# Projection of a streaming encoder layer: heads transposed in pairs, and the latent queries' transposes at another place

## The chip, the cores and the metric

The kernel runs on one core of a Trainium2 chip. The metric is the device time of one execution in microseconds (us). The engines are called as in the profile: PE (TensorE, its weight loads apart as PEld), DVE (VectorE), ACT (ScalarE), POOL (GpSimd) and SP, which issues most DMAs. Each engine runs its own instructions in order, and they wait for one another by semaphores.

## The reference, cut to what matters

One layer is applied to 2048 new prompt rows and to 32 sample rows with a cache of 512. Every row is normed and multiplied by one wide matrix; its columns are split, the latent queries go through a second small product, and parts of the heads are rotated by position:

```python
h = rms_norm(x, attn_norm)
q_lat, kv_lat, kr_raw, qb_raw, kb_raw, vb_raw, iq_raw, ik_raw, iw = split(h @ w_in)      # 2024 columns
qa = (rms_norm(q_lat, q_a_norm) @ w_q_b).reshape(b, l, 8, 64 + 32)   # latent-attention queries
qa_nope, qa_rope = qa[..., :64], rope(qa[..., 64:], pos)
qB = partial_rope(qb_raw.reshape(b, l, 8, 64), pos, 16)              # sparse-attention queries
iq = partial_rope(iq_raw.reshape(b, l, 8, 64), pos, 16)              # index queries
```

Dense attention reads qa, an indexer scores keys with iq, sparse attention reads qB; an output product, a gated feed-forward net and norms follow. All of it is computed; the change touches how the three kinds of queries (qa, qB, iq) are transposed, stored and read back.

## The kernel before, in words

The stages run one after the other: `project` (this change), `keys_and_sample` (keys and values of all rows, and the whole attention of the 32 sample rows), `attend_prompt`, `mix_out` and `ffn`. The first stage hands its queries on in the DRAM array `qT` (row tile, kind, head width, half, head, 128 rows): kind 0 is qB, 1 is iq, 2 is qa, each head transposed so that its width lies on the partitions.

`project` handles 17 row tiles of 128 rows (0 to 16; tile 16, LAST, holds the sample rows). For tile i, `z_products(i)` on PE multiplies the row tile, split in two parts xt_hi and xt_lo, by the split weights: three products for each of 8 k blocks (`split_products`, lines 95 to 97), in four column chunks CH of 512, 512, 512 and 488, one PSUM bank each (zp). ACT evicts each chunk (L269) as z. DVE norms and rotates z into zr (L434 to L440, and the helper `rotate`, L408 to L413).

What comes after zr is done an iteration later, in four further PSUM banks (pb). Ahead of the last chunk of z_products(i), PE turns the normed latent of tile i-1 (`turn_latent`, L346, bank step B_QL); behind that chunk `post(i-1)` runs: two products with w_q_b (L354, steps B_QA0 and B_QA1, evicted by ACT to qa), then 16 transposes, one for each 64-wide head of qB and iq (L361, steps B_QB0, B_QB1, B_IQ0, B_IQ1; each transpose takes 128 columns of zr, of which the first 64 result rows are used), then, when DVE has rotated qa into qar (`rotate_qa`, L453 and `rotate`), 8 transposes of 96-wide heads of qar (L366, steps B_T0, B_T1). ACT evicts each step (`take_fill`, L295), and SP stores six pieces in a row tile (`store_q`, L201).

The order on the engines around the joint between two iterations is written out by hand:

- PE: chunk 3 of z_products(i), post(i-1), z_products(i+1), whose start waits for xt_hi and xt_lo of tile i+1.
- ACT, `take_z(i)` and then the loop body: evictions of the chunks (ahead of chunk 2 the square of the next x, L251; ahead of chunk 3 the latent), sums of squares, B_QA0, then xt_hi of tile i+1 (`cut`, L245), B_QA1, and the other steps of post(i-1).
- DVE, `body(i)`: means, `rotate_qa(i-1)`, xt_lo of tile i+1 (`cut`, L397), `z_rows(i)`.
- SP: `load(i+1)` (L194, L195), `store_q(i-1)`, `store_z(i)` (L212 to L216).

`free` (PE) makes a step wait until the step before in its bank is evicted. NB = 9 is the number of steps in a tile, by which s_tr (steps made) and s_ev (steps evicted) are counted. In `keys_and_sample`, POOL loads the sample's queries from qT (L594 to L607), and PE uses them in `sample_piece`.

Of the kernel before, what the change touches and what calls it, by code (L numbers as in the profile page):

```python
# [29 lines left out]
P = 128  # L30
# [93 lines left out]
def project(nc, io, scr):  # L124

    with ExitStack() as ctx:
# [19 lines left out]
        turned = [qt[:, a, :, :] for a in range(2)]  # L146
        turned += [stage[k][:, a * 512:(a + 1) * 512].rearrange("p (h q) -> p h q", h=4) for k in (2, 3) for a in range(2)]
        zp = [m.ps(f"zp{c}") for c in range(4)]
# [11 lines left out]
        s_qr = m.sem("qa_rotated")  # L160
        s_zst, s_qst = m.sem("zr_stored"), [m.sem(f"q_stored{n}") for n in range(6)]
        block = ctx.enter_context(nc.Block())
        N_CONST = 6
        CH = [(0, 512), (512, 1024), (1024, 1536), (1536, NCOL)]

        B_QL, B_QA0, B_QA1, B_QB0, B_QB1, B_IQ0, B_IQ1, B_T0, B_T1 = range(9)
        NB = 9
        BANK = {B_QL: 0, B_QA0: 1, B_QA1: 2, B_QB0: 3, B_QB1: 0, B_IQ0: 3, B_IQ1: 0, B_T0: 1, B_T1: 2}
        ZST = 9 * 16

        @block.sync
        def _(sp):
            def load_w(k):
                if k >= S:
                    sp.wait_ge(s_wlo, k - S + 1)
                sp.dma_start(stage[k % S][:, :], io["w_in"][k * P:(k + 1) * P, :]).then_inc(s_w[k % S], 16)

            sp.dma_start(g_attn[:, :], io["g_attn"]).then_inc(s_gain, 16)
            load_w(0)
            sp.dma_start(xt[:, :, :], io["xT"][0, :, :, :]).then_inc(s_xt, 16)  # L180
            sp.dma_start(x[:, :], io["x"][0:P, :]).then_inc(s_x, 16)
            for k in range(1, KD):
                load_w(k)
            for src, dst in ((io["g_q"], g_q[:, :]), (io["g_kv"], g_kv[:, :]),
                             (io["rope16"], rope16[:, :, :, :]), (io["rope32"], rope32[:, :, :, :]),
                             (io["ident"], ident[:, :]),
                             (io["w_q_b"].rearrange("(k p) n -> p k n", p=P), wqb[:, :, :])):
                sp.dma_start(dst, src).then_inc(s_const, 16)

            def load(i):  # L190
                sp.wait_ge(s_sq, i)
                sp.wait_ge(s_hi, i)
                sp.wait_ge(s_lo, i)
                sp.dma_start(xt[:, :, :], io["xT"][i, :, :, :]).then_inc(s_xt, 16)  # L194
                sp.dma_start(x[:, :], io["x"][ts(i, P), :]).then_inc(s_x, 16)  # L195

            def store_q(i):
                for n, bank in enumerate((B_QB0, B_QB1, B_IQ0, B_IQ1, B_T0, B_T1)):
                    sp.wait_ge(s_ev, (i + 1) * NB + bank + 1)
                    rows = QK if bank >= B_T0 else DH  # L200
                    sp.dma_start(scr["qT"][i, n // 2, 0:rows, n % 2, :, :], turned[n][0:rows, :, :]).then_inc(s_qst[n], 16)  # L201

            def store_z(i):
                sp.wait_ge(s_zr, i + 1)
                if isinstance(i, int) and i == LAST:
                    r, k = slice(0, NEW), slice(LASTK * P, TK * P)
                    o, dst, n = "s_", r, NEW
                else:
                    o, dst, k, n = "p_", ts(i, P), ts(i, P), P
                for name, c, w in (("latent", C_KV, KVL), ("krope", C_KR, ROPE), ("k", C_KB, NKV * DH),  # L210
                                   ("v", C_VB, NKV * DH), ("ik", C_IK, DI)):
                    sp.dma_start(io[o + name][dst, :], zr[0:n, c:c + w]).then_inc(s_zst, 16)  # L212
                sp.dma_start(scr["krow"][k, 0:R_KB], zr[:, C_KV:C_KV + R_KB]).then_inc(s_zst, 16)
                sp.dma_start(scr["kbv"][k, :], zr[:, C_KB:C_IQ]).then_inc(s_zst, 16)
                sp.dma_start(scr["ik"][k, :], zr[:, C_IK:C_IW]).then_inc(s_zst, 16)
                sp.dma_start(scr["iw"][i, :, :], zr[:, C_IW:NCOL]).then_inc(s_zst, 16)  # L216

            load(1)
            store_z(0)
            with sp.Fori(1, LAST) as i:  # L220
                load(i + 1)
                store_q(i - 1)
                store_z(i)
            store_q(LAST - 1)
            store_z(LAST)
            store_q(LAST)
            sp.wait_ge(s_zst, T * ZST)
            for n in range(6):
                sp.wait_ge(s_qst[n], (T + 1) * 16)

# [5 lines left out]
        def _(act):  # L236

            act.sem_inc(s_ev, NB)
            for n in range(6):
                act.sem_inc(s_qst[n], 16)  # L240
            def cut(i):
# [15 lines left out]
            def take_z(i, steady=False):  # L257
# [21 lines left out]
            def take_fill(i, b):  # L279
# [3 lines left out]
                if b == B_QL:  # L283
                    out, src = qlt[:, :, :], src[:, 0:QL]
                elif b in (B_QA0, B_QA1):
                    h = 4 * (b - B_QA0)
                    out, src = qa[:, h:h + 4, :], src[:, 0:4 * QK]
                else:
                    rows = QK if b >= B_T0 else DH
                    n = b - B_QB0  # L290
                    out, src = turned[n][0:rows, :, :], src[0:rows, :]
                    act.wait_ge(s_qst[n], (i + 1) * 16)
                if b in (B_QA0, B_QL):
# [3 lines left out]
            def post(i, b0):  # L297
                for b in range(b0, NB):
                    take_fill(i, b)
# [11 lines left out]
            act.wait_ge(s_wlo, KD)  # L311
            with act.Fori(1, LAST) as i:
                take_z(i, steady=True)
# [3 lines left out]
            take_z(LAST)  # L317
            post(LAST - 1, B_QA0)
            take_fill(LAST, B_QL)
            post(LAST, B_QA0)  # L320

        @block.tensor
        def _(pe):
            def z_products(i):
                pe.wait_ge(s_hi, i + 1)
                pe.wait_ge(s_lo, i + 1)
                for c, (a, b) in enumerate(CH):
                    if c == len(CH) - 1 and not (isinstance(i, int) and i == 0):
                        turn_latent(i - 1)
# [11 lines left out]
            def turn_latent(i):  # L341

                pe.wait_ge(s_zr, i + 1)
                free(i, B_QL, B_IQ1)
                for k in range(3):
# [3 lines left out]
            def post(i):  # L349
                pe.wait_ge(s_ev, (i + 1) * NB + B_QL + 1)  # L350
                for n, b in enumerate((B_QA0, B_QA1)):
# [4 lines left out]
                    mm.then_inc(s_tr, 1)  # L356
                for b, frm, c in ((B_QB0, B_IQ0, C_QB), (B_QB1, B_QL, C_QB + 4 * DH), (B_IQ0, B_QB0, C_IQ), (B_IQ1, B_QB1, C_IQ + 4 * DI)):
                    free(i, b, frm)
                    for h in range(4):

                        mm = pe.transpose(pb[BANK[b]][:, h * P:(h + 1) * P], zr[:, c + h * DH:c + h * DH + P], ident[:, :])  # L361
                    mm.then_inc(s_tr, 1)
                pe.wait_ge(s_qr, i + 2)
# [19 lines left out]
            pe.wait_ge(s_const, 16 * N_CONST)  # L383
            with pe.Fori(1, T) as i:
                z_products(i)
                post(i - 1)
            turn_latent(LAST)
            post(LAST)

        @block.vector  # L390
# [109 lines left out]
def keys_and_sample(nc, io, scr, kv):  # L500
# [7 lines left out]
    with ExitStack() as ctx:  # L508
# [49 lines left out]
        def _(sp):  # L558
# [20 lines left out]
            for g in range(G):  # L579
                sp.wait_ge(s_obt, g + 1)  # L580
                for h in range(4):
                    a = HA * VA + (4 * g + h) * DH
                    sp.dma_start(scr["o"][LAST * P:LAST * P + NEW, a:a + DH], out_b[h * NEW:(h + 1) * NEW, g, :]).then_inc(s_store, 16)
            sp.wait_ge(s_store, 16 * (5 + 4 * G))
# [3 lines left out]
        def _(pool):  # L588
# [17 lines left out]
            for g in range(G):  # L606
                pool.dma_start(qb[g * DH:(g + 1) * DH, :, :], scr["qT"][LAST, 0, 0:DH, g, :, 0:NEW]).then_inc(in_qb, 16)  # L607
            pool.dma_start(vb[:, 0:last, :], blocks(io["c_v"][old, :])).then_inc(in_vb, 16)
# [4 lines left out]
        def _(pe):  # L613
# [49 lines left out]
            def sample_piece(j):  # L663
# [54 lines left out]
                if j == 12:  # L718
                    pe.wait_ge(in_qb, 32)
                    pe.wait_ge(s_oat, 1)  # L720
# [795 lines left out]
def attend_prompt(nc, io, scr, kv):  # L1516
# [12 lines left out]
    with ExitStack() as ctx:  # L1529
# [118 lines left out]
        def _(pe):  # L1648
# [5 lines left out]
            def product(n, h, c):  # L1654
# [8 lines left out]
                for a in range(a0, a0 + w0, 512):  # L1663
# [4 lines left out]
                    else:  # L1668
                        k = h - HA
                        mm = stacked(to, qb_hi[:, k, :], qb_lo[:, k, :], kv["KB"][:, k // (HB // NKV), a:a + w])  # L1670
                mm.then_inc(t_fill.sem, 1)
# [39 lines left out]
            def index_unit(n, q):  # L1711
# [4 lines left out]
                t_relu.wait(pe, n, q)  # L1716
                h = q // t.U
                stacked(p_i[:, 0:w], qi_hi[:, h, :], qi_lo[:, h, :], kv["KB"][:, NKV, a:a + w]).then_inc(t_ifill.sem, 1)
# [409 lines left out]
```

## Time and profile before

| what | value |
|---|---|
| median of 3 runs | 4021.95 us (4019.14 to 4025.28) |
| span of the profiled execution | 4030.5 us |
| PE busy | 3675.7 us, 91% of the span |
| DVE, ACT, POOL busy | 2164.7, 1674.0, 1382.2 us |
| loop of the projection | about 60 to 530 us of the span |

The profile is one execution; its span is the time from the first to the last instruction. PE is busy in 91% of it, but busy is not bound: in every stage the reader has to ask which wait ends last. A row of a timeline has the start and the length in us, the engine, line and operation, what is written from what, how many were merged, and in brackets how long the engine was idle before and what ended that.

### The profile page before, as it was taken

Reading aid. Unit: us, or ns where it says so; the run is one execution under the profiler, and the core shown is the slowest. Engines: PE = TensorE matmul, PEld = TensorE weight load, DVE = VectorE, ACT = ScalarE, POOL = GpSimd, SP = SyncE. Lnnn points to the kernel's source line nnn. Section 1 sums busy time; section 2 is a strip of 40 time slices with the busy share of each in tenths; the row PEclk is TensorE's granted clock in tenths of the full one; section 3 lists DMA queues with packets and bytes.
Section 4 is the critical chain, followed back from the end, with each engine's and each line's share of the span. In section 5 each row is a group of like instructions: output and inputs, shape, how many; then the busy total and the mean of one; then the engine's idle time right before and its main releaser. Section 6 shows DMA issues by size and latency. Waiting matters only on the chain. (4 is left out here: it accounts for less than half of the span.)

```text
span 4030.5 us, 57699 instructions
## 1 busy us (share of the span) xinstructions
PE 3675.7 (91%) x20367; PEld 2824.8 (70%) x20367; DVE 2164.7 (54%) x4098; ACT 1674.0 (42%) x3126; POOL 1382.2 (34%) x894
## 2 busy tenths in 40 slices
PE   7999978787888888899888898999999999999998
PEld 6777744555565555666566776888788788889986
DVE  4222237499998889999994433441344044224411
ACT  4333322455666666676655222331332133223311
POOL 0000010455565555665300001444444444443332
PEclk9999989689999999999999999999999999999999
DMA  4232231201000000000000654334434243433321
GB/s 166 80 90 88 77 94 46 53 28 34 27 21 21 21 21 17 18 10 18 11 16 23 229 205 149 94 100 145 119 94 144 96 122 95 156 110 94 83 105 59
DMA packets 325589, 320.24 MB, mean 79 GB/s; under 512 B 44576, under 2 KB 261424, under 8 KB 325344
## 3 DMA queue, kind: packets, MB, share of 16 engines
q1 hardware_dynamic: 310576, 265.30, 22.3%
q0 software_dynamic: 7488, 25.87, 1.8%
q10 hardware_dynamic: 7344, 26.74, 1.6%
q8 instruction: 103, 1.69, 0.2%
q14 instruction: 78, 0.64, 0.1%
HBM read 247.66 MB, written 70.19 MB: 79 GB/s over the span
## 5 line engine op out<-in xcount | busy, mean ns | idle before, releaser
L1948 DVE TENSOR_SCALAR_CACHE_REDUCE at_hit<-at_score,at_su 128x384 bf16<-128x384 f32 (+13 forms) x406 | 599.6, 1477 | 5.1
L1394 DVE TENSOR_TENSOR ff_a_lo<-ff_prod,ff_a_hi 128x512 f32 (+1 forms) x110 | 410.7, 3734 | 170.8 <-ACT ff_a_hi L1346 170.8
L1249 POOL TENSOR_TENSOR fh_w_lo<-fh_stage,fh_w_hi 128x2048 fp32r<-128x2048 f32 x67 | 309.2, 4615 | 463.6 <-ACT fh_w_hi L1332 463.6
L1680 PE MATMUL at_p_t<-at_ident,at_prob 128*128 128x128 f32 x2176 | 334.6, 290 | 145.5 <-ACT at_prob L1760 144.7
L1249 POOL TENSOR_TENSOR ff_w_lo<-fh_stage,ff_w_hi 128x2048 fp32r<-128x2048 f32 (+1 forms) x68 | 296.2, 4356 | 431.8 <-ACT ff_w_hi L1332 412.8
L1760 ACT ACTIVATE at_prob<-at_prob,at_st 128x1024 f32<-128x1024 f32 (+7 forms) x384 | 342.9, 896 | 170.1 <-DVE at_st L1917 169.8
L1680 PEld LDWEIGHTS at_p_t<-at_ident,at_prob 128*128 128x128 f32 x2176 | 250.7, 145 | 226.1 <-ACT at_prob L1760 195.1
L1857 POOL TENSOR_TENSOR at_rel<-at_rel,at_iws 128x512 f32<-128x512 f32 (+3 forms) x304 | 284.0, 934 | 340.3 <-ACT at_rel L1782 262.9
L1775 ACT ACTIVATE at_probt<-at_p_t 128x512 f32<-128x512 f32 (+3 forms) x640 | 313.9, 533 | 165.9 <-PE at_p_t L1680 162.5
L1342 ACT ACTIVATE ff_prod<-ff_bank 128x512 f32<-128x512 f32 (+1 forms) x110 | 57.0, 518 | 646.2 <-PE ff_bank L97 646.1
L95 PE MATMUL ff_bank<-fh_h_hi,fh_w_hi 128*128 128x512 f32 (+1 forms) x880 | 309.8, 352 | 10.5 <-DVEq L1381 6.9
L1863 POOL TENSOR_TENSOR at_score<-at_rel,at_score 128x512 f32<-128x512 f32 (+3 forms) x266 | 303.4, 1141 | 20.8
L96 PE MATMUL ff_bank<-fh_h_lo,fh_w_hi 128*128 128x512 f32 (+1 forms) x880 | 310.4, 353 | 0.0
L96 PE MATMUL ff_bank<-fh_h_lo,ff_w_hi 128*128 128x512 f32 (+1 forms) x880 | 309.8, 352 | 0.0
L97 PE MATMUL ff_bank<-fh_h_hi,fh_w_lo 128*128 128x512 f32 (+1 forms) x880 | 309.7, 352 | 0.0
L97 PE MATMUL ff_bank<-fh_h_hi,ff_w_lo 128*128 128x512 f32 (+1 forms) x880 | 309.1, 351 | 0.0
L1667 PE MATMUL at_p_s<-kv_KA,at_qa 96*128 96x512 f32 (+3 forms) x640 | 297.0, 583 | 13.2 <-DMA at_prob<-in_causal_bias 9.0
L95 PE MATMUL ff_bank<-fh_h_hi,ff_w_hi 128*128 128x512 f32 (+1 forms) x880 | 308.6, 351 | 0.0
L1408 DVE TENSOR_TENSOR ff_x<-ff_bank,ff_x 128x512 f32<-128x512 f32 (+1 forms) x34 | 23.2, 691 | 472.1 <-PE ff_bank L97 472.0
L1392 DVE TENSOR_TENSOR ff_prod<-ff_bank,ff_prod 128x512 f32<-128x512 f32 (+1 forms) x110 | 64.8, 589 | 355.1 <-ACT ff_prod L1342 355.1
L95 PE MATMUL pj_zp<-pj_w_hi,pj_xt_hi 128*128 128x512 f32 (+1 forms) x544 | 218.4, 402 | 27.0 <-DVE pj_w_lo L474 16.3
L1332 ACT ACTIVATE fh_w_hi<-fh_stage 128x2048 fp32r<-128x2048 f32 x67 | 128.0, 1910 | 231.6 <-PE ff_bank L97 231.6
(313 smaller groups left out, 8052.2 us busy)
## 6 DMA issues: line engine op xcount, KB each, us to landing
fh_stage<-in_w_gate SPq DMA_DIRECT2D x86, 512.0 KB, 3.9
fh_stage<-in_w_up SPq DMA_DIRECT2D x86, 512.0 KB, 5.1
fh_stage<-in_w_down SPq DMA_DIRECT2D x40, 1024.0 KB, 5.1
pj_xt<-in_xT SPq DMA_DIRECT2D x17, 512.0 KB, 3.4
pj_x<-in_x SPq DMA_DIRECT2D x17, 512.0 KB, 4.2
mx_o<-scr_o SPq DMA_DIRECT2D x17, 512.0 KB, 7.1
mx_x<-in_x SPq DMA_DIRECT2D x17, 512.0 KB, 3.6
scr_x<-mx_x ACTq DMA_DIRECT2D x17, 512.0 KB, 8.0
```

Of the source, the lines that this page charges most:

```text
L95: pe.matmul(out, lhs[0], rhs[0], start=start, stop=False)
L96: pe.matmul(out, lhs[0], rhs[1], start=False, stop=False)
L97: return pe.matmul(out, lhs[1], rhs[0], start=False, stop=stop)
L1249: pool.tensor_tensor(w_lo[a][:, 0:w], stage[a][:, 0:w], w_hi[a][:, 0:w].bitcast(F32), ALU.subtract).then_inc(s_wlo, 1)
L1394: dve.tensor_tensor(a_lo[:, ds(2 * q + a, 1), to], prod[b][:, 0:gr.Nh].unsqueeze(1), a_hi[:, ds(2 * q + a, 1), to].bitcast(F32), ALU.subtr ...
L1667: mm = pe.matmul(to, qa[:, h, :], kv["KA"][:, h, a:a + w], start=True, stop=True)
L1680: mm = pe.transpose(p_t[t_turn.at(n, f) % 2][:, b * P:(b + 1) * P], prob[h % 2][:, a + b * P:a + (b + 1) * P], ident[:, :])
L1760: act.activation(to, to, ACT.Exp, bias=negm[:, h:h + 1], scale=-1.0, accum_out=rsum2[:, c, h:h + 1]).then_inc(t_exp.sem, 1)
L1775: act.activation(probt[a][:, 0:w, :], p_t[a][:, 0:w * P], ACT.Copy).then_inc(t_pt.sem, 1)
L1857: pool.tensor_tensor(r, r, iws[:, h:h + 1].broadcast_to([P, w]), ALU.mult).then_inc(t_wtd.sem, 1)
L1863: pool.tensor_tensor(to, r, base, ALU.add).then_inc(t_acc.sem, 1)
L1948: step(dve.tensor_scalar(h_, s_, cand.bitcast(F32), 0.0, ALU.is_ge, ALU.add, cnt))
```

## The change

Heads of qB and iq are transposed in pairs: one 128-column transpose holds two 64-wide heads, an even one in the partitions 0 to 63 and an odd one in 64 to 127, so 8 transposes take the place of 16 and steps B_QB, B_IQ the place of four. Each eviction has all 128 partitions, and each step is stored with two DMAs, one for each half of the partitions, so the heads lie in qT in another order (even ones, then odd ones); readers pick them by `stored(h)` or by other slices. The transposes of qar leave `post` and become `turn_qa(i-2)`, which PE runs in z_products(i) behind the first column chunk; ACT evicts them there too, and SP stores them in `store_qa(i-2)` behind the loads. Iteration 1 is written out ahead of the loop, and the last turns and stores stand behind it. NB is now 7. The vector engine's program in `project` is unchanged. In `keys_and_sample` POOL loads qB of the sample with four DMAs in place of two.

```diff
+def stored(h):
+
+    return h % 2 * 4 + h // 2
...
-        B_QL, B_QA0, B_QA1, B_QB0, B_QB1, B_IQ0, B_IQ1, B_T0, B_T1 = range(9)
-        NB = 9
-        BANK = {B_QL: 0, B_QA0: 1, B_QA1: 2, B_QB0: 3, B_QB1: 0, B_IQ0: 3, B_IQ1: 0, B_T0: 1, B_T1: 2}
+        B_QL, B_QA0, B_QA1, B_QB, B_IQ, B_T0, B_T1 = range(7)
+        NB = 7
+        BANK = {B_QL: 0, B_QA0: 1, B_QA1: 2, B_QB: 3, B_IQ: 0, B_T0: 1, B_T1: 2}
...
             def store_q(i):
-                for n, bank in enumerate((B_QB0, B_QB1, B_IQ0, B_IQ1, B_T0, B_T1)):
+                for n, bank in enumerate((B_QB, B_IQ)):
                     sp.wait_ge(s_ev, (i + 1) * NB + bank + 1)
-                    rows = QK if bank >= B_T0 else DH
-                    sp.dma_start(scr["qT"][i, n // 2, 0:rows, n % 2, :, :], turned[n][0:rows, :, :]).then_inc(s_qst[n], 16)
+                    for odd in range(2):
+                        sp.dma_start(scr["qT"][i, n, 0:DH, odd, :, :], turned[n][odd * DH:(odd + 1) * DH, :, :]).then_inc(s_qst[n], 16)
+
+            def store_qa(i):
+                for n, bank in enumerate((B_T0, B_T1)):
+                    sp.wait_ge(s_ev, (i + 1) * NB + bank + 1)
+                    sp.dma_start(scr["qT"][i, 2, 0:QK, n, :, :], turned[2 + n][0:QK, :, :]).then_inc(s_qst[2 + n], 16)
...
-            with sp.Fori(1, LAST) as i:
+            load(2)
+            store_q(0)
+            store_z(1)
+            with sp.Fori(2, LAST) as i:
                 load(i + 1)
+                store_qa(i - 2)
                 store_q(i - 1)
                 store_z(i)
+            store_qa(LAST - 2)
             store_q(LAST - 1)
             store_z(LAST)
+            store_qa(LAST - 1)
             store_q(LAST)
+            store_qa(LAST)
...
                 for c, (a, b) in enumerate(CH):
+                    if c == 1 and not (isinstance(i, int) and i < 2):
+                        take_fill(i - 2, B_T0)
+                        take_fill(i - 2, B_T1)
...
                 for c, (a, b) in enumerate(CH):
+                    if c == 1 and not (isinstance(i, int) and i < 2):
+                        turn_qa(i - 2)
...
-                for b, frm, c in ((B_QB0, B_IQ0, C_QB), (B_QB1, B_QL, C_QB + 4 * DH), (B_IQ0, B_QB0, C_IQ), (B_IQ1, B_QB1, C_IQ + 4 * DI)):
+                for b, frm, c in ((B_QB, B_QB, C_QB), (B_IQ, B_QL, C_IQ)):
                     free(i, b, frm)
-                    for h in range(4):
-
-                        mm = pe.transpose(pb[BANK[b]][:, h * P:(h + 1) * P], zr[:, c + h * DH:c + h * DH + P], ident[:, :])
+                    for pair in range(4):
+                        mm = pe.transpose(pb[BANK[b]][:, pair * P:(pair + 1) * P], zr[:, c + pair * P:c + (pair + 1) * P], ident[:, :])
                     mm.then_inc(s_tr, 1)
+
+            def turn_qa(i):
                 pe.wait_ge(s_qr, i + 2)
                 for n, b in enumerate((B_T0, B_T1)):
                     for h in range(4):
...
-            with pe.Fori(1, T) as i:
+            z_products(1)
+            post(0)
+            with pe.Fori(2, T) as i:
                 z_products(i)
                 post(i - 1)
+            turn_qa(LAST - 1)
             turn_latent(LAST)
             post(LAST)
+            turn_qa(LAST)
...
             for g in range(G):
-                pool.dma_start(qb[g * DH:(g + 1) * DH, :, :], scr["qT"][LAST, 0, 0:DH, g, :, 0:NEW]).then_inc(in_qb, 16)
+                for odd in range(2):
+                    pool.dma_start(qb[g * DH:(g + 1) * DH, 2 * odd:2 * odd + 2, :],
+                                   scr["qT"][LAST, 0, 0:DH, odd, 2 * g:2 * g + 2, 0:NEW]).then_inc(in_qb, 16)
...
-                        mm = stacked(to, qb_hi[:, k, :], qb_lo[:, k, :], kv["KB"][:, k // (HB // NKV), a:a + w])
+                        at = stored(k)
+                        mm = stacked(to, qb_hi[:, at, :], qb_lo[:, at, :], kv["KB"][:, k // (HB // NKV), a:a + w])
```

## Rows read from the trace of the kernel before

**Rows 1.** The profile's first line.
```profile
span 4030.5 us, 57699 instructions
```

**Rows 2.** Windows view: stretch, length, busy of PE, PEld, DVE, ACT, POOL, clock, DMA.
```profile
120.00:300.00 180.00, 175.62 (x802) 136.94 (x801) 49.46 (x222) 65.00 (x132) 0.00 (x0) 1.00 0.28 85
```

**Rows 3.** Timeline of one joint, and of PE's restart four iterations later.
```profile
288.61 1.04 PE L361 MATMUL pj_pb<-pj_ident,pj_zr 128*128 128x128 f32 x8
...
288.81 0.49 ACT L295 ACTIVATE pj_qa<-pj_pb 128x384 f32<-128x384 f32 x1 [0.25 <-PE pj_pb L354]
...
289.33 0.43 DVE L453 COPY pj_qar<-pj_qa 128x512 f32<-128x512 f32 x1 [1.96 <-ACT pj_qa L295]
...
291.13 1.23 DVE L397 TENSOR_TENSOR pj_xt_lo<-pj_xt,pj_xt_hi 128x1024 fp32r<-128x1024 f32 x1
...
291.15 1.08 PE L366 MATMUL pj_pb<-pj_ident,pj_qar 128*96 128x128 f32 x8
...
292.59 0.49 PE L95 MATMUL pj_zp<-pj_w_hi,pj_xt_hi 128*128 128x512 f32 x1 [0.36 <-DVE pj_xt_lo L397]
...
414.09 0.49 PE L95 MATMUL pj_zp<-pj_w_hi,pj_xt_hi 128*128 128x512 f32 x1 [0.36 <-DVE pj_xt_lo L397]
```

**Rows 4.** Lines view, shapes apart, PE, 60 to 530 us: busy, mean ns, idle before.
```profile
L95 PE MATMUL pj_zp<-pj_w_hi,pj_xt_hi 128*128 128x512 f32 x369 | 146.7, 398 | 5.5 <-DVE pj_xt_lo L397 5.5
...
L361 PE MATMUL pj_pb<-pj_ident,pj_zr 128*128 128x128 f32 x240 | 32.6, 279 | 4.9 <-ACT pj_qt L295 4.9
L366 PE MATMUL pj_pb<-pj_ident,pj_qar 128*96 128x128 f32 x120 | 16.2, 278 | 0.6
```

**Rows 5.** Timeline of PE where three transposes stand between z chunks.
```profile
309.00 0.40 PE L96 MATMUL pj_zp<-pj_w_lo,pj_xt_hi 128*128 128x512 f32 x1
309.24 0.40 PE L97 MATMUL pj_zp<-pj_w_hi,pj_xt_lo 128*128 128x512 f32 x1
309.47 0.49 PE L346 MATMUL pj_pb<-pj_ident,pj_zr 128*128 128x128 f32 x3
...
310.02 0.38 PE L96 MATMUL pj_zp<-pj_w_lo,pj_xt_hi 128*128 128x488 f32 x1
310.24 0.38 PE L97 MATMUL pj_zp<-pj_w_hi,pj_xt_lo 128*128 128x488 f32 x1
```

**Rows 6.** Timeline: square of the next x, the latent's eviction, the products it feeds.
```profile
307.45 1.06 ACT L251 ACTIVATE pj_squares<-pj_x 128x1024 bf16<-128x1024 f32 x1 [2.69 <-DMA pj_x<-in_x]
...
310.25 0.48 ACT L295 ACTIVATE pj_qlt<-pj_pb 128x384 f32<-128x384 f32 x1
314.91 3.63 PEld L354 LDWEIGHTS pj_pb<-pj_wqb,pj_qlt 128*128 128x128 f32 x12
```

**Rows 7.** DMA view: stores of 96-row pieces, count, size, median us to landing.
```profile
scr_qT<-pj_stage SPq DMA_DIRECT2D x34, 192.0 KB, 2.4
```

**Rows 8.** The sample's group B queries: ns min/median/max, first and last start us.
```profile
L723 PE MATMUL kt_p_s<-kt_kb_t,kt_qb x4: 189/431/693, 672.7 to 673.7; 64*128 64x512 f32 x2, 64*128 64x32 f32 x2
...
L607 POOL DMA_DIRECT2D kt_qb<-scr_qT x2: 637/638/639, 565.3 to 565.9; - x2
```

**Rows 9.** Timeline of PE at its two longest waits in the projection.
```profile
47.02 0.79 PE L95 MATMUL pj_zp<-pj_w_hi,pj_xt_hi 128*128 128x512 f32 x1 [5.22 <-DVE pj_xt_lo L397]
...
52.70 0.40 PE L96 MATMUL pj_zp<-pj_w_lo,pj_xt_hi 128*128 128x512 f32 x1
...
538.93 0.90 PE L346 MATMUL pj_pb<-pj_ident,pj_zr 128*128 128x128 f32 x3 [3.71 <-DVE pj_zr L413]
```

**Rows 10.** Windows view of the clock around these waits, columns as in rows 2.
```profile
45.50:46.50 1.00, 0.00 (x0) 0.00 (x0) 0.95 (x1) 1.00 (x3) 0.00 (x0) 0.66 0.00 0
...
537.00:538.00 1.00, 0.00 (x0) 0.00 (x0) 0.93 (x7) 0.00 (x0) 0.00 (x0) 0.67 0.93 303
```

**Rows 11.** Timeline of the last rotation of the loop, in the tail.
```profile
532.33 0.43 DVE L453 COPY pj_qar<-pj_qa 128x512 f32<-128x512 f32 x1 [1.96 <-ACT pj_qa L295]
...
534.12 0.62 DVE L434 SCALAR_TENSOR_TENSOR pj_zr<-pj_z,pj_stat,pj_g_q 128x384 f32<-128x384 f32 x1
```

More of the change, by code:

```diff
@@ L146, in project @@
         turned = [qt[:, a, :, :] for a in range(2)]
-        turned += [stage[k][:, a * 512:(a + 1) * 512].rearrange("p (h q) -> p h q", h=4) for k in (2, 3) for a in range(2)]
+        turned += [stage[2][:, a * 512:(a + 1) * 512].rearrange("p (h q) -> p h q", h=4) for a in range(2)]
         zp = [m.ps(f"zp{c}") for c in range(4)]
@@ L160, in project @@
         s_qr = m.sem("qa_rotated")
-        s_zst, s_qst = m.sem("zr_stored"), [m.sem(f"q_stored{n}") for n in range(6)]
+        s_zst, s_qst = m.sem("zr_stored"), [m.sem(f"q_stored{n}") for n in range(4)]
         block = ctx.enter_context(nc.Block())
@@ L164, in project @@
         CH = [(0, 512), (512, 1024), (1024, 1536), (1536, NCOL)]
-        B_QL, B_QA0, B_QA1, B_QB0, B_QB1, B_IQ0, B_IQ1, B_T0, B_T1 = range(9)
-        NB = 9
-        BANK = {B_QL: 0, B_QA0: 1, B_QA1: 2, B_QB0: 3, B_QB1: 0, B_IQ0: 3, B_IQ1: 0, B_T0: 1, B_T1: 2}
+        B_QL, B_QA0, B_QA1, B_QB, B_IQ, B_T0, B_T1 = range(7)
+        NB = 7
+        BANK = {B_QL: 0, B_QA0: 1, B_QA1: 2, B_QB: 3, B_IQ: 0, B_T0: 1, B_T1: 2}
+        QST = [32, 32, 16, 16]
         ZST = 9 * 16
@@ L219, in _ @@
             store_z(0)
-            with sp.Fori(1, LAST) as i:
+            load(2)
+            store_q(0)
+            store_z(1)
+            with sp.Fori(2, LAST) as i:
                 load(i + 1)
+                store_qa(i - 2)
                 store_q(i - 1)
                 store_z(i)
+            store_qa(LAST - 2)
             store_q(LAST - 1)
             store_z(LAST)
+            store_qa(LAST - 1)
             store_q(LAST)
+            store_qa(LAST)
             sp.wait_ge(s_zst, T * ZST)
-            for n in range(6):
-                sp.wait_ge(s_qst[n], (T + 1) * 16)
+            for n in range(4):
+                sp.wait_ge(s_qst[n], (T + 1) * QST[n])
         @block.gpsimd
@@ L238, in _ @@
             act.sem_inc(s_ev, NB)
-            for n in range(6):
-                act.sem_inc(s_qst[n], 16)
+            for n in range(4):
+                act.sem_inc(s_qst[n], QST[n])
             def cut(i):
@@ L288, in take_fill @@
                 else:
-                    rows = QK if b >= B_T0 else DH
-                    n = b - B_QB0
+                    rows = QK if b >= B_T0 else P
+                    n = b - B_QB
                     out, src = turned[n][0:rows, :, :], src[0:rows, :]
-                    act.wait_ge(s_qst[n], (i + 1) * 16)
+                    act.wait_ge(s_qst[n], (i + 1) * QST[n])
                 if b in (B_QA0, B_QL):
@@ L297, in post @@
             def post(i, b0):
-                for b in range(b0, NB):
+                for b in range(b0, B_T0):
                     take_fill(i, b)
@@ L311, in _ @@
             act.wait_ge(s_wlo, KD)
-            with act.Fori(1, LAST) as i:
+            take_z(1, steady=True)
+            cut(2)
+            post(0, B_QA1)
+            rstd(2)
+            with act.Fori(2, LAST) as i:
                 take_z(i, steady=True)
@@ L318, in _ @@
             post(LAST - 1, B_QA0)
+            take_fill(LAST - 1, B_T0)
+            take_fill(LAST - 1, B_T1)
             take_fill(LAST, B_QL)
             post(LAST, B_QA0)
+            take_fill(LAST, B_T0)
+            take_fill(LAST, B_T1)
         @block.tensor
@@ L343, in turn_latent @@
                 pe.wait_ge(s_zr, i + 1)
-                free(i, B_QL, B_IQ1)
+                free(i, B_QL, B_IQ)
                 for k in range(3):
@@ L582, in _ @@
                     a = HA * VA + (4 * g + h) * DH
-                    sp.dma_start(scr["o"][LAST * P:LAST * P + NEW, a:a + DH], out_b[h * NEW:(h + 1) * NEW, g, :]).then_inc(s_store, 16)
+                    at = (h % 2 * 2 + h // 2) * NEW
+                    sp.dma_start(scr["o"][LAST * P:LAST * P + NEW, a:a + DH], out_b[at:at + NEW, g, :]).then_inc(s_store, 16)
             sp.wait_ge(s_store, 16 * (5 + 4 * G))
@@ L594, in _ @@
             for g in range(G):
-                src = scr["qT"][LAST, 1, 0:DI, :, :, :].rearrange("d e h t -> d (e h) t")[:, g:HI:G, 0:NEW]
-                pool.dma_start(qi[:, 4 * g:4 * g + 4, :], src).then_inc(in_qi, 16)
+                pool.dma_start(qi[:, 4 * g:4 * g + 4, :], scr["qT"][LAST, 1, 0:DI, g, :, 0:NEW]).then_inc(in_qi, 16)
             for h in range(4):
@@ L718, in sample_piece @@
                 if j == 12:
-                    pe.wait_ge(in_qb, 32)
+                    pe.wait_ge(in_qb, 64)
                     pe.wait_ge(s_oat, 1)
@@ L1716, in index_unit @@
                 t_relu.wait(pe, n, q)
-                h = q // t.U
+                h = stored(q // t.U)
                 stacked(p_i[:, 0:w], qi_hi[:, h, :], qi_lo[:, h, :], kv["KB"][:, NKV, a:a + w]).then_inc(t_ifill.sem, 1)
```

## The prediction

> **What bounds the kernel now.** The change lies in the projection, so the stage comes first and the page's averages last. The span is 4030.5 us [rows 1]; the loop over 16 later row tiles fills about 60 to 530 us of it, with TensorE busy 175.6 of 180 us at a granted clock of 1.00 [rows 2]. That looks like a stage bound by TensorE, and the reader should not stop there. Two starts of the first z product, four iterations apart, give the period: (414.09 - 292.59) / 4 = 30.38 us [rows 3]. Both carry the same note: TensorE sat idle 0.36 us until VectorE had written xt_lo. The lines view says that it is so in every iteration: 5.5 us of idle in the 15 iterations, all of it put down to xt_lo [rows 4]. So the iteration is not closed by TensorE's amount of work. It is closed by a chain that leaves TensorE when the second half of the latent queries (QA1) is done and comes back with xt_lo.
>
> The joint between two iterations shows that chain [rows 3]. ScalarE evicts QA1 at 288.81; VectorE's rotation of the latent queries starts at 289.33; its xt_lo cut starts at 291.13 and takes 1.23 us, to 292.36; TensorE starts the next z products at 292.59. Beside it, TensorE turns 16 heads (from 288.61), waits, turns the 8 rotated latent heads (291.15 to 292.23), and then still waits. All 24 transposes lie in the shadow of the ScalarE and VectorE chain.
>
> **The change part by part.** (1) *Eight of 16 head transposes go.* They cost 32.6 us for 240, that is 1.09 us per eight and iteration [rows 4], but in the shadow: none of the chain's links reads what they write, and no line of VectorE's program is changed. The rotation still stands ahead of the xt_lo cut in VectorE's order, and the wait for QA1 ahead of both. So nothing is gained here; what is late next is what was late before. The 0.36 us of idle plus the time of the removed and moved transposes becomes idle: TensorE ends its eight transposes near 289.65 (288.61 + 1.04) and starts z at 292.59, so it will sit idle 2.94 us in each of the 15 joints of the loop, where it now sits idle for fractions of a microsecond at a time [rows 3].
>
> (2) *The turn of the latent queries is moved behind the first z chunk.* There it has no cover. z chunks are issued back to back, so each iteration gets longer by what eight transposes take in that stream. Bounds: at the other place where transposes already stand between chunks, three of them (turn of the normalised latent) stretch 309.24 to 310.02; two z steps there are 0.24 and 0.22, so three cost 0.32 us, 0.107 each and 0.85 for eight [rows 5]. At the other end, the eight with their last drain are busy 16.2 us in 15 iterations, 1.08 us each [rows 4]. I take 0.96, half way, since the drain is partly hidden by the next z product. The z products of 2 to 16 hold 15 such turns: 15 x 0.96 = 14.4 us (12.8 to 16.2). Its operands are there long before (the rotation of that tile is one iteration old), so it waits for nothing. The Trainium skill, page "TensorE: Matmul & The Clock Gate", section "Back-to-back issue gap", gives about 81 ns for each load and matmul pair of 128 columns: an estimate by it is 0.65 us for eight and 9.7 us for 15; the row here shows 0.107 us and decides.
>
> (3) *ScalarE's two evictions of the turned latent queries move behind the first z eviction.* Behind them on ScalarE stand the second z eviction, which waits for the second z chunk anyhow, and then the square of x, which today starts at 307.45, after ScalarE has waited 2.69 us for x [rows 6]. The two are over before either can start: 0 us. If that cover went, the price would be the same two evictions that the joint no longer has.
>
> (4) *SP's queue.* The store of the turned latent queries is now two DMAs behind the loads of the next x and ahead of the other stores. It waits for evictions that are already done when SP gets there. If its two transfers push x back by their whole 2.4 us (the median to landing of a store of 192 KB from pj_stage [rows 7]), the square of x starts at 309.9 instead of 307.45, and the eviction of the latent ahead of the QA products, behind a z eviction, ends about 2 us later than today. Those products start at 314.91 [rows 6], over 4 us after today's end of that eviction. Covered. The number of stores, six per iteration, and their sizes stay.
>
> (5) *Head, tail and readers.* In the tail the last rotation and turn follow each other as before; nothing on that chain is removed, so 0. On POOL's queue the group B queries of the sample come in four loads instead of two, 0.64 us of issue each, so 1.3 us later for what is queued behind; the products that read them start at 672.7, over 100 us after the issue [rows 8]. 0. The head order in the later stages changes addresses only. 0.
>
> (6) *The clock.* This is the unknown term. The trace of before has no joint with 2.94 us of idle. It has two larger waits of TensorE inside the projection, and in both the granted clock fell from 1.00 to 0.50. In the first, idle since 41.80 (47.02 less 5.22), the mean of 0.66 over 45.5 to 46.5 puts the fall at 45.82, 4.0 us after work stopped [rows 9, 10]. In the second, idle since 535.22, the 0.67 puts it at 537.34, 2.1 us after [rows 9, 10]. Idle of at most 0.36 us in the loop never brought a fall [rows 2 to 4]. 2.94 us lies between the shorter delay and the longer: by proportion (2.94 - 2.1) / (4.0 - 2.1) = 0.44 of the joints, 6.6 of 15. Price of one fall: from 47.02 to 52.70 thirteen z steps took 5.68 us [rows 9], against 13 x 0.24 = 3.1 us [rows 5], so 2.6 us lost, at a step of 0.44 for 0.24. A joint's fall comes after a shorter idle, partly before z restarts, so less of z runs slow: I take 1.8, between 1.0 and 2.6. 6.6 x 1.8 = 11.9 us; bounds 0 (no fall) and 15 x 2.6 = 39 us.
>
> Sum: 14.4 + 11.9 = 26.3 us. The profiled span, 4030.5, is 8.6 us over the median of the three runs, 4021.95 (4019.14 to 4025.28); the sum is a difference made on the profiled execution, and scaling it by their ratio changes it by 0.05 us. 4021.95 + 26.3 = 4048.
>
> **Rivals.** *No fall of the clock.* For it: the two falls were waits of 3.7 us and more [rows 9], longer than 2.94. Against: one came 2.1 us after work stopped. Then only the 14.4 us stay: 4036. *A fall in every joint.* The same row of 2.1 us, taken as the rule: 14.4 + 39 = 53, 4075. The Trainium skill, page "TensorE: Matmul & The Clock Gate", section "HAM oscillation — how this bites in real kernels", describes such a loop, where the wait between bursts brings the half clock back in each iteration; it speaks against this change, and the two falls here agree with it as far as they go.
>
> *Faster: the vector chain gets shorter when less runs beside it.* Place: VectorE from 289.33 to 292.36. If 16 transposes, four evictions and the stores beside it stretch it today, the smaller crowd lets xt_lo come sooner, and from 0.96 us sooner (before 291.4) the iteration wins. At the most TensorE goes from its eight transposes straight to z at 289.7: 2.9 less 0.96 is 1.9 us an iteration, 29 us in 15, 3993. Against: in the tail, where no z products follow, the same rotation takes 532.33 to 534.12, 1.79 us, as in the loop (289.33 to 291.13, 1.80) [rows 3, 11]. There is nothing to give back. *No change: the moved turn finds cover.* It would need a wait inside the z products that the 0.96 us fill. The views show none: TensorE's idle in the loop is all at the joint and between the transposes [rows 4]. 4022.
>
> **How the numbers follow.** Forecast, falls in some joints: 0.60, own range 4040 to 4058 (12.8 + 3 x 1.8 to 16.2 + 8 x 2.5). No fall: 0.20, 4035 to 4038. Fall in every joint: 0.07. No change: 0.07. Faster: 0.06. The first two hold 0.80, so the range runs from the lower bound without falls, less the 3 us by which the runs of before differ, to the forecast's upper end: 4032 to 4060. About 0.2%, 8 us, is what a measurement of this kernel can tell from no change. Slower by more: 0.60 + 0.20 + 0.07 = 0.87; within it 0.07; faster 0.06.
>
> **What would show it.** Right: the period of the first z product grows from 30.38 by about 1 us where the clock stays; the idle before it goes from 0.36 to near 2.9, still put down to xt_lo; VectorE's times in the joint stay; 0.50 in the clock's row in some iterations, right after the joint. Wrong: the idle before z stays under 1 us, or the first z product starts earlier after QA1 than 3.8 us (288.81 to 292.59).

## The result, and the profile after

| kernel | median us (lowest to highest, runs) | ratio to before, 95% interval |
|---|---|---|
| before | 4022.6 (4019.14 to 4025.28, 4) | |
| changed | 4073.09 (4059.98 to 4075.25, 4) | 1.0117 [1.0101, 1.0132] |

The change makes the kernel 50 us slower. The prediction had the direction and the causes, but its time, 4048, and its range, up to 4060, were too low.

The profile after is that of the fastest of the four runs, 4059.98 us. Its first line, and the lines view of TensorE from 60 to 550 us (group, count, busy us, mean ns, idle before):

```profile
span 4058.2 us, 57204 instructions
```

```profile
L95 PE MATMUL pj_zp<-pj_w_hi,pj_xt_hi 128*128 128x512 f32 x354 | 152.6, 431 | 46.5 <-DVE pj_xt_lo L433 46.5
```

The idle ahead of the first z product has grown from 5.5 us [rows 4] to 46.5, about 3.1 in each of the 15 joints, and it is still xt_lo that ends it. The timeline of one joint shows the chain of [rows 3], each step as long as it was:

```profile
102.27 4.03 PE L385 MATMUL pj_pb<-pj_wqb,pj_qlt 128*128 128x384 f32 x12
...
106.14 1.04 PE L391 MATMUL pj_pb<-pj_ident,pj_zr 128*128 128x128 f32 x8
...
106.34 0.49 ACT L316 ACTIVATE pj_qa<-pj_pb 128x384 f32<-128x384 f32 x1 [0.25 <-PE pj_pb L385]
...
106.86 0.43 DVE L489 COPY pj_qar<-pj_qa 128x512 f32<-128x512 f32 x1 [1.96 <-ACT pj_qa L316]
...
108.66 1.22 DVE L433 TENSOR_TENSOR pj_xt_lo<-pj_xt,pj_xt_hi 128x1024 fp32r<-128x1024 f32 x1
```

```profile
78.89 0.49 PE L95 MATMUL pj_zp<-pj_w_hi,pj_xt_hi 128*128 128x512 f32 x1 [2.95 <-DVE pj_xt_lo L433]
...
84.57 1.03 PE L398 MATMUL pj_pb<-pj_ident,pj_qar 128*96 128x128 f32 x8
...
110.34 0.49 PE L95 MATMUL pj_zp<-pj_w_hi,pj_xt_hi 128*128 128x512 f32 x1 [3.17 <-DVE pj_xt_lo L433]
```

Eight transposes are gone from the joint and eight have moved, and in their place stands idle time, 2.95 and 3.17 us; the turn of the latent queries stands at 84.57, inside the z products. The period is 110.34 - 78.89 = 31.45 us where it was 30.38 [rows 3]. That is with the clock at 1.00. The windows view of the 3 us from each restart of the z products (stretch, length, busy of PE, PEld, DVE, ACT and POOL, granted clock, DMA share, GB/s) shows how often it was not:

```profile
78.90:81.90 3.00, 3.00 (x13) 2.47 (x14) 2.81 (x16) 0.00 (x0) 0.00 (x0) 1.00 0.32 74
110.30:113.30 3.00, 2.96 (x13) 2.42 (x14) 2.79 (x17) 0.00 (x0) 0.00 (x0) 1.00 0.36 85
141.80:144.80 3.00, 3.00 (x9) 2.40 (x10) 2.79 (x18) 0.00 (x0) 0.00 (x0) 0.64 0.35 80
174.80:177.80 3.00, 2.96 (x13) 2.43 (x14) 2.79 (x18) 0.00 (x0) 0.00 (x0) 1.00 0.35 79
206.30:209.30 3.00, 3.00 (x9) 2.37 (x10) 2.79 (x18) 0.00 (x0) 0.00 (x0) 0.69 0.35 79
239.10:242.10 3.00, 3.00 (x7) 2.42 (x8) 2.79 (x16) 0.00 (x0) 0.00 (x0) 0.50 0.38 87
273.00:276.00 3.00, 2.98 (x7) 2.41 (x8) 2.82 (x16) 0.00 (x0) 0.00 (x0) 0.50 0.39 89
307.00:310.00 3.00, 2.96 (x7) 2.39 (x8) 2.82 (x16) 0.00 (x0) 0.00 (x0) 0.52 0.39 89
339.80:342.80 3.00, 3.00 (x9) 2.39 (x10) 2.79 (x18) 0.00 (x0) 0.00 (x0) 0.63 0.35 78
372.80:375.80 3.00, 3.00 (x13) 2.46 (x14) 2.79 (x18) 0.00 (x0) 0.00 (x0) 1.00 0.34 77
404.20:407.20 3.00, 2.95 (x9) 2.36 (x10) 2.79 (x17) 0.00 (x0) 0.00 (x0) 0.71 0.35 82
437.30:440.30 3.00, 3.00 (x7) 2.42 (x8) 2.79 (x18) 0.00 (x0) 0.00 (x0) 0.50 0.34 78
471.30:474.30 3.00, 2.98 (x7) 2.41 (x8) 2.79 (x18) 0.00 (x0) 0.00 (x0) 0.50 0.36 81
505.20:508.20 3.00, 3.00 (x7) 2.42 (x8) 2.81 (x16) 0.00 (x0) 0.00 (x0) 0.50 0.38 88
539.40:542.40 3.00, 2.97 (x7) 2.40 (x8) 2.79 (x18) 0.00 (x0) 0.00 (x0) 0.50 0.35 79
```

In 11 of 15 joints the clock was at 0.50, 1.2 GHz in place of 2.4, in part or throughout (called a fall from here on): 7 z products started in those 3 us where 13 do at the full clock. The stretches begin at the restarts, so their starts also give the periods. From the exact starts in the timeline, the periods are 31.45 to 31.46 us where no fall follows, 32.74 to 33.04 where it is short, and 33.87 to 34.24 where the clock is low through the restart: a fall costs 1.3 to 2.8 us.

The next stage starts with a load on SP's queue; its row before, in the profile after, and in a second profile of the same changed kernel (run e5 below) gives the end of the projection:

```profile
554.25 0.37 SPq L559 DMA_DIRECT2D kt_ident<-in_ident  x1
```

```profile
592.58 0.37 SPq L595 DMA_DIRECT2D kt_ident<-in_ident  x1
```

```profile
599.36 0.37 SPq L595 DMA_DIRECT2D kt_ident<-in_ident  x1
```

38.3 us later in the fastest run and 45.1 us later in another. The later stages of the profiled execution of before took 4030.5 - 554.2 = 3476.3 us, those after 4058.2 - 592.6 = 3465.6. The code of that stretch is the same but for addresses and two loads, and it takes 3465.6 to 3477.1 us in the profiles of this document; nothing of the change is read from it.

### The profile page after: what moved, and what is told of

Its sections match the earlier page's. It is cut to its first block and busy times, and to the rows that moved or that the text cites. A ratio compares the mean times of both kernels' runs of the same rounds, so it can differ in the third digit from the quotient of the medians.

```text
span 4058.2 us, 57204 instructions
## 1 busy us (share of the span) xinstructions
PE 3666.5 (90%) x20231; PEld 2820.4 (69%) x20231; DVE 2160.5 (53%) x4098; ACT 1652.7 (41%) x3092; POOL 1383.7 (34%) x896
## 5 line engine op out<-in xcount | busy, mean ns | idle before, releaser
L95 PE MATMUL pj_zp<-pj_w_hi,pj_xt_hi 128*128 128x512 f32 (+1 forms) x544 | 229.4, 422 | 68.6 <-DVE pj_xt_lo L433 51.7
L96 PE MATMUL pj_zp<-pj_w_lo,pj_xt_hi 128*128 128x512 f32 (+1 forms) x544 | 224.2, 412 | 0.0
```

The lines of the kernel that those rows point to most:

```text
L95: pe.matmul(out, lhs[0], rhs[0], start=start, stop=False)
L96: pe.matmul(out, lhs[0], rhs[1], start=False, stop=False)
```

## The experiments

Theory: the joint is closed by VectorE's order (rotation, then xt_lo), so removed transposes give nothing; the moved turn costs its own time; and the idle that both leave lets the clock fall. The rivals are stated with each run. Each is compared with the kernel before on the same chip, whose medians there were 4025.28 us (e1 to e4), 4022.48 (e5 to e7) and 4025.93 (e8 and e9).

**e1: the wait filled.** Edit to the changed kernel:

```diff
-                    for pair in range(4):
+                    for pair in list(range(4)) * 3:
```

> The changed kernel, with each group of four pair transposes made three times over (same operands, same result, 16 transposes more than needed in each post step). They fill the wait of TensorE at the joint: about 3 us of idle there become about 0.9 us, nothing else moves, since VectorE's xt_lo still ends the wait. Theory (part of the loss is the granted clock, which falls after the long wait): no 0.50 in the clock's rows of the loop, period 31.45 us in every iteration, about 4022 + 15 x 1.07 = 4038 us, some 35 us faster than the changed kernel although it does more work. Rival (the whole loss comes from the moved turn, its evictions and stores, and the clock only marks the wait): no gain, about 4073 us.

Measured: 4037.4 us, ratio 1.003 [1.002, 1.0041]. The windows view of the whole loop and the timeline of two restarts:

```profile
80.00:520.00 440.00, 423.11 (x2014) 338.36 (x2014) 117.93 (x534) 136.86 (x280) 0.00 (x0) 1.00 0.28 83
```

```profile
263.28 2.78 PE L391 MATMUL pj_pb<-pj_ident,pj_zr 128*128 128x128 f32 x24
267.26 0.49 PE L95 MATMUL pj_zp<-pj_w_hi,pj_xt_hi 128*128 128x512 f32 x1 [1.20 <-DVE pj_xt_lo L433]
...
298.49 0.49 PE L95 MATMUL pj_zp<-pj_w_hi,pj_xt_hi 128*128 128x512 f32 x1 [1.20 <-DVE pj_xt_lo L433]
```

16 useless transposes per iteration make the changed kernel 36 us faster. The clock stays at 1.00 and the period is 31.23 us (31.45 was expected), in three periods 0.05 more. So some 36 of the 50 us go with the wait at the joint: at most 15 x 0.22 = 3.3 of them with the 0.22 us between 31.45 and 31.23, for which see the last section, and the rest with the clock. The moved turn carries 31.23 - 30.38 = 0.85 us an iteration, not the rest.

**e2: the moved turn alone**, single heads as before. Edit to the kernel before (on PE; ACT, SP and the written-out iterations follow as in the change):

```diff
                 for c, (a, b) in enumerate(CH):
+                    if c == 1 and not (isinstance(i, int) and i < 2):
+                        turn_qa(i - 2)
...
+            def turn_qa(i):
                 pe.wait_ge(s_qr, i + 2)
```

> The kernel before, with the second half of the change alone: the turn of the rotated latent queries behind the first column chunk an iteration later, 16 single-head transposes as before. Theory: the moved turn costs what eight transposes take in the stream of z products, 1.07 us an iteration, about 4038 us; the idle at the joint is about 1.5 us and the clock stays at 1.00. Rival (the moved turn with its evictions and stores carries the whole loss): about 4073 us. Second rival (the clock falls after 1.5 us of idle as well): 4050 to 4073 us with 0.50 in the clock's rows.

Measured: 4044.04 us, ratio 1.0049 [1.0032, 1.0066]. The period is 31.23 us again, so the moved turn costs what it costs in e1. But with an idle of 1.48 us there is a fall now and then, in 3 of 14 periods, of 1.54 us each (32.77 or 32.78). One of them, from the first restart shown to the second, and the clock there:

```profile
235.64 0.49 PE L95 MATMUL pj_zp<-pj_w_hi,pj_xt_hi 128*128 128x512 f32 x1 [1.48 <-DVE pj_xt_lo L429]
...
268.41 0.49 PE L95 MATMUL pj_zp<-pj_w_hi,pj_xt_hi 128*128 128x512 f32 x1 [1.48 <-DVE pj_xt_lo L429]
```

```profile
235.00:241.00 6.00, 5.36 (x17) 4.28 (x17) 4.90 (x25) 0.00 (x0) 0.00 (x0) 0.72 0.30 66
```

The second rival was right that falls occur here, wrong on their number.

**e3: the pairs alone**, the latent turn back in its place. Edit to the changed kernel (ACT and SP follow):

```diff
                 for c, (a, b) in enumerate(CH):
-                    if c == 1 and not (isinstance(i, int) and i < 2):
-                        turn_qa(i - 2)
...
+                turn_qa(i)
+
             def turn_qa(i):
                 pe.wait_ge(s_qr, i + 2)
```

> The changed kernel with the first half of the change alone: heads transposed in pairs, eight transposes in place of 16, but the turn of the rotated latent queries back at the end of the same post step. Theory (the transposes lie in the shadow of the chain from QA1 through VectorE's rotation to xt_lo): period 30.38 us as before, idle before the first z product still 0.36 us and about 1.5 us of new idle ahead of the latent turn, no fall of the clock: 4022 us, within 4 us. Rival (TensorE's work closes the iteration): 16 times 1.09 us less, about 4005 us. Rival (pair stores or evictions of 128 partitions cost something): above 4030 us.

Measured: 4034.36 us, ratio 1.0026 [1.0015, 1.0038]: no gain, and 9 us of loss that was not expected. Timeline of one joint, and the clock there:

```profile
196.35 1.04 PE L382 MATMUL pj_pb<-pj_ident,pj_zr 128*128 128x128 f32 x8
198.89 1.08 PE L390 MATMUL pj_pb<-pj_ident,pj_qar 128*96 128x128 f32 x8 [1.50 <-DVE pj_qar L439]
200.33 0.79 PE L95 MATMUL pj_zp<-pj_w_hi,pj_xt_hi 128*128 128x512 f32 x1 [0.36 <-DVE pj_xt_lo L423]
```

```profile
199.00:205.00 6.00, 5.64 (x22) 4.45 (x23) 5.59 (x25) 1.17 (x3) 0.00 (x0) 0.72 0.59 153
```

The time of the removed transposes is idle ahead of the latent turn, 1.50 us, and the idle of 0.36 ahead of z is untouched: the shadow is shown. In 3 of 14 periods a fall follows here too (31.9 in place of 30.38), 4.6 us in the profiled run. What the other half of the 9 us is was not settled. It is not in the projection of the profiled run, which ends 4.0 us later than before (558.21 after 554.25):

```profile
558.21 0.37 SPq L585 DMA_DIRECT2D kt_ident<-in_ident  x1
```

**e4: VectorE's order exchanged.** Edit to the changed kernel:

```diff
                 z_means(i)
-                rotate_qa(i - 1)
                 if not last:
                     cut(i + 1)
+                rotate_qa(i - 1)
                 z_rows(i)
```

> The changed kernel with two steps of VectorE exchanged in the projection: xt_lo of the next row tile is cut ahead of the rotation of the latent queries, not behind it. Theory (VectorE's order is what closes the iteration): xt_lo ends about 1.3 us after xt_hi, near 1.2 us after the end of the QA products instead of 3.8 us, z products restart about 2.6 us earlier with an idle of a few tenths, the clock stays at 1.00: period 31.45 - 2.6 = 28.85 us, 4022 - 15 x 1.53 = 3999 us, faster than before as well. Rival (something other than VectorE's order, such as the work of TensorE or of ScalarE, closes the joint): idle and period change little, above 4030 us.

Measured: 3996.66 us, ratio 0.9924 [0.9907, 0.994], faster than both kernels. Timeline of TensorE, and the cut that ends its wait:

```profile
221.78 0.49 PE L95 MATMUL pj_zp<-pj_w_hi,pj_xt_hi 128*128 128x512 f32 x1 [0.62 <-DVE pj_xt_lo L433]
...
249.03 1.04 PE L391 MATMUL pj_pb<-pj_ident,pj_zr 128*128 128x128 f32 x8
250.69 0.49 PE L95 MATMUL pj_zp<-pj_w_hi,pj_xt_hi 128*128 128x512 f32 x1 [0.62 <-DVE pj_xt_lo L433]
```

```profile
249.01 1.23 DVE L433 TENSOR_TENSOR pj_xt_lo<-pj_xt,pj_xt_hi 128x1024 fp32r<-128x1024 f32 x1 [1.22 <-ACT pj_xt_hi L263]
```

The period is 28.91 us, and the clock is 1.00 through the loop. One line moved on an engine that is busy for little more than a quarter of the loop [rows 2] turns the change from 50 us slower to 29 us faster.

**e5: the changed kernel again**, unedited.

> The changed kernel itself once more, for a second profile and for its spread: its four runs lie at 4060 and at 4072 to 4075 us, and the profile shown is that of the lowest. Theory (the time follows how many of the 15 joints meet a fall of the clock, each 1.3 to 2.6 us): a run near 4073 has falls in 13 to 15 joints, at a period near 34.05 us, and the projection ends some 13 us later than in the first profile; everything outside the projection takes the same within 10 us. Rival (the spread comes from the later stages): the projection ends at 593 us as in the first profile.

Measured: 4074.41 us (4068.06 to 4082.49), ratio 1.0137 [1.0119, 1.0156]. The profiled run, of span 4069.4, has falls in 13 of 15 joints, and the projection ends 6.8 us later than in the first profile. The clock over the middle of its loop:

```profile
143.00:346.00 203.00, 184.66 (x762) 144.97 (x762) 49.30 (x222) 57.35 (x120) 0.00 (x0) 0.91 0.25 77
```

Of these two profiles the longer has more falls; 6.8 us of the 11.2 us between their spans is the projection, where some 13 were expected, and the rest lies in the later stages. Two profiles do not show that the whole spread of this kernel comes from its falls.

**e6: half the filling.** As e1, with `* 2` in place of `* 3`.

> As e1_filled, but each group of pair transposes made twice in place of three times: about 2 us of idle are left at the joint, between the changed kernel's 2.95 and the 1.2 of e1_filled. Theory: falls in some of the joints, 4040 to 4060 us, between 4037 and 4073; where no fall, period 31.23 us. Rival (only idle near 3 us brings falls): no fall, 4037 us.

Measured: 4045.98 us, ratio 1.0061 [1.0044, 1.0078]. The idle is 2.07 us, the period 31.24 and 32.76 in 4 of 14, where the clock fell. One of them:

```profile
141.20 0.49 PE L95 MATMUL pj_zp<-pj_w_hi,pj_xt_hi 128*128 128x512 f32 x1 [2.08 <-DVE pj_xt_lo L433]
...
173.96 0.49 PE L95 MATMUL pj_zp<-pj_w_hi,pj_xt_hi 128*128 128x512 f32 x1 [2.07 <-DVE pj_xt_lo L433]
```

With 1.20, 2.07 and about 3.1 us of idle the profiled runs show 0, 4 and 11 or 13 falls, and the medians are 4037, 4046 and 4073. The number of transposes ahead of the idle, 24, 16 and 8, changes along with its length, and these runs cannot tell which of the two decides.

**e7: the exchange in the kernel before.** The edit of e4, made to the kernel before.

> The kernel before with the exchange of e4_cut_first alone: xt_lo cut ahead of the rotation. Theory: xt_lo no longer closes the joint, but now TensorE does: 16 transposes (to about 291.1 on the joint of before), then a wait for the rotated latent queries, which come 1.2 us later than before (near 292.3), then their eight transposes, then z near 293.4 in place of 292.6: period 31.2 us, 4025 + 15 x 0.8 = 4037 us, slower than before. The pairs and the moved turn, worth nothing alone, are then worth the difference to e4_cut_first, some 40 us. Rival (the exchange alone brings the gain): 3997 us as e4_cut_first.

Measured: 4019.79 us, ratio 0.9991 [0.9982, 1.0001]. The joint now ends with the latent turn, as expected, but the period is 30.12 us, 0.26 shorter than before, not 0.8 longer. My expectation had the rotation 1.2 us later. It is later by less, because the cut fits into time in which VectorE waited for QA1 (1.96 us, the L453 row of [rows 3]):

```profile
255.91 1.23 DVE L397 TENSOR_TENSOR pj_xt_lo<-pj_xt,pj_xt_hi 128x1024 fp32r<-128x1024 f32 x1 [1.22 <-ACT pj_xt_hi L245]
...
257.06 0.42 DVE L453 COPY pj_qar<-pj_qa 128x512 f32<-128x512 f32 x1
...
258.86 1.08 PE L366 MATMUL pj_pb<-pj_ident,pj_qar 128*96 128x128 f32 x8 [0.43 <-DVE pj_qar L413]
```

**e8 and e9: each half of the change with the exchange.** The edit of e4, made to the kernels of e2 and e3.

> e2_move_alone (16 single-head transposes, the latent turn behind the first z chunk) with xt_lo cut ahead of the rotation. Theory: the joint now ends with TensorE's own 16 transposes, about 6.2 to 6.3 us after the QA products begin (5.5 in e4_cut_first, 7.85 in the kernel before), and the moved turn adds 0.85: period about 29.7 us, 4022 - 15 x 0.7 = 4012 us; so with the exchange the eight removed transposes are worth the 15 us to e4_cut_first. Rival (the pairs are worth nothing in any order): 3997 us.

> e3_pair_alone (transposes in pairs, the latent turn at the end of the same post step) with xt_lo cut ahead of the rotation. Theory: the joint ends with the latent turn, which waits for the rotation as in e7_before_cut_first, so the eight removed transposes only lengthen that wait: period 30.12 us as there, 4019 us, or up to 10 us more where the longer idle brings falls of the clock. Rival (the pairs alone carry the gain of e4_cut_first): 3997 us.

Measured: e8 4012.99 us, ratio 0.9968 [0.9956, 0.998], period 29.75 to 29.83 (expected 4012); e9 4019.21 us, ratio 0.9984 [0.9975, 0.9994], period 30.12 (expected 4019). The ends of two joints in a row, first of e8, then of e9:

```profile
226.19 1.14 PE L387 MATMUL pj_pb<-pj_ident,pj_zr 128*128 128x128 f32 x8 [0.33 <-ACT pj_qt L311]
...
255.99 1.14 PE L387 MATMUL pj_pb<-pj_ident,pj_zr 128*128 128x128 f32 x8 [0.33 <-ACT pj_qt L311]
```

```profile
202.57 1.08 PE L390 MATMUL pj_pb<-pj_ident,pj_qar 128*96 128x128 f32 x8 [1.90 <-DVE pj_qar L439]
...
232.69 1.08 PE L390 MATMUL pj_pb<-pj_ident,pj_qar 128*96 128x128 f32 x8 [1.90 <-DVE pj_qar L439]
```

In e8 TensorE's own transposes end the joint; in e9 the latent turn does, after 1.90 us of idle, and 3 of its 14 periods have a fall (31.67 to 31.69 us), as its expectation allowed. e7 and e8 have none. Together:

| medians, us | kernel before | pairs alone | moved turn alone | both |
|---|---|---|---|---|
| rotation first | 4022 to 4026 | 4034 | 4044 | 4073 |
| xt_lo first | 4020 | 4019 | 4013 | 3997 |

The pairs save nothing in the upper row and, without the moved turn, next to nothing in the lower one; with the moved turn and the exchange they are worth 16 us.

## Why the prediction was right in its causes and wrong in its size

*What bounds the kernel: right.* The joint was named as a chain through VectorE that ends with xt_lo; e4 shows it by taking the rotation out of that chain.

*Step 1, nothing gained by the removed transposes, idle of 2.94 us: right* (2.95 to 3.2 measured; 1.50 in e3, where they alone are removed).

*Step 2, the moved turn at 0.96 us: slightly high.* It is 0.85 in e1 and e2, the lower bound from [rows 5]. In the changed kernel the undisturbed period grows by 1.07; the other 0.22 is in the joint, see the last section. The 81 ns that the Trainium skill, page "TensorE: Matmul & The Clock Gate", section "Back-to-back issue gap", gives for a load and matmul pair of 128 columns would have made it 0.65 by estimate; the trace does not agree and decides for 0.107 each.

*Steps 3 and 4, the covers: held.* From the restart of z to the QA products the timelines have 102.27 - 78.89 = 23.38 us after and 284.74 - 262.21 = 22.53 before: 0.85 longer, the turn alone. No eviction or load shows in it. The rows of before:

```profile
262.21 0.49 PE L95 MATMUL pj_zp<-pj_w_hi,pj_xt_hi 128*128 128x512 f32 x1 [0.36 <-DVE pj_xt_lo L397]
...
284.74 4.03 PE L354 MATMUL pj_pb<-pj_wqb,pj_qlt 128*128 128x384 f32 x12
```

*Step 5, the tail at 0: not so in the profiles.* From the last restart of z to the next stage's first load it takes 592.58 - 539.43 = 53.15 us after and 554.25 - 505.21 = 49.04 before, 4.1 more, at a mean granted clock of 0.85 against 0.93. The fall at the last restart is part of it; no run takes the rest apart.

*Step 6, the clock: this is the step that failed.* That the clock falls was there, and the price of a fall nearly so: the ten falls inside the measured periods of the first profile add 20.2 us (539.43 - 78.89 less 14 x 31.45), 2.0 each, where 1.8 was taken. The count was mis-sized: 11 and 13 of 15 joints in place of 6.6. The share 0.44 came from two delays between the end of work and the fall, 2.1 and 4.0 us, read as the ends of a spread, with each joint drawn for itself. Both readings were poor. Falls come even in joints with 1.5 us of idle (e2, e3), so the shorter delay was no lower end. Nor need the wait outlast a delay, as the share 0.44 supposed: in the rows of 141.80, 206.30, 339.80 and 404.20 above the clock fell only after z had restarted. The mean of 0.69 over 206.30 to 209.30 puts that fall at 207.44, 1.15 us after the restart. And the joints are not independent in the profiles: each of the 13 joints of the two profiles (11 and 13 falls) whose period came to 33.87 us or more is followed by another fall, against 11 of the other 15. Four in a row, in the windows view of the changed kernel's idle stretches, where a mean between 1.00 and 0.50 gives the instant:

```profile
436.00:437.00 1.00, 0.00 (x0) 0.00 (x0) 1.00 (x2) 0.00 (x0) 0.00 (x0) 0.58 0.87 195
470.00:471.00 1.00, 0.00 (x0) 0.00 (x0) 1.00 (x2) 0.00 (x0) 0.00 (x0) 0.65 0.88 195
504.00:505.00 1.00, 0.00 (x0) 0.00 (x0) 1.00 (x2) 0.00 (x0) 0.00 (x0) 0.71 0.88 199
538.00:539.00 1.00, 0.00 (x0) 0.00 (x0) 1.00 (x2) 0.00 (x0) 0.00 (x0) 0.78 0.90 201
```

The falls stand at 436.16, 470.30, 504.42 and 538.56, that is 34.12 to 34.14 us apart, close to the stretched period (33.87 to 34.24). In e2 and e6, where the idle is shorter, a single fall is followed by two or three undisturbed periods before the next. That the stretched period keeps the joint in step with the falls is the likely reading of these distances, not shown: no run took the period away to test it.

With 13 falls of 2.0 to 2.3 us, 26 to 30, and 15 x 1.07 = 16, the projection is 42 to 46 us longer, and e5 shows 45.1. From there to the 50 us between the medians some 5 us stay open.

*The rivals.* "A fall in every joint" (4075) was the nearest. It had a chance of 0.07 beside 0.60 for falls in some, and the range was cut off below it. That it came within 2 us is in part luck: it holds 15 x 2.6 = 39 us of falls where 26 to 30 are measured, and some 5 us of the loss have no account. The page "TensorE: Matmul & The Clock Gate" of the Trainium skill, section "HAM oscillation — how this bites in real kernels", describes a wait that brings the half clock back in every iteration; 11 and 13 of 15 is close to that. e1 shows a cure here, work in place of the wait. "Faster": VectorE's steps are as long with less beside them (1.80 us from rotation to cut in both kernels). "No change": no cover was found.

## What to carry to other kernels

Ask of removed work whether it stands in the shadow of a wait; if it does, its removal makes the wait longer, and on TensorE a longer wait in a loop can cost more in granted clock than the work did. Before moving work out of a joint, look at what ends the joint: here the order of two steps on VectorE, and with these exchanged the same change gained 29 us in place of losing 50. And give a cost that recurs in each iteration the chance that it recurs in all of them: iterations are not independent draws.

## What the runs showed of the hardware that was not expected

Two things. TensorE's granted clock fell after idle far shorter than the two waits in the kernel before: 1.48 us in e2, and 1.50 us ahead of eight transposes in e3, where the fall comes at the restart of z; 1.20 us behind 24 transposes brought none in e1. And the first z product of a joint does not always start equally soon after xt_lo: at 110.34 it is 0.46 us after the cut's end (108.66 + 1.22), where before it is 0.23 (292.59 after 292.36) [rows 3]; this makes the 0.22 us between the periods 31.45 and 31.23. It does not go by the length of the idle: in e4, with 0.62 us of idle, it is 0.45 (250.69 after 249.01 + 1.23), and with 2.07 us in e6 it does not occur. The kernels that show it have eight transposes in the joint (changed, e4), those with 16 or more ahead of z (before, e1, e2, e3, e6) do not; the cause is open.
